# A third row buffer shared with the weight staging ring, row loads one chunk earlier, and DELTA, the start of the mixer, at 0.02 of a chunk in the place of 0.10

### What is the reference?

```python
h = rms_norm(x, norm1_g) * (1.0 + sc1) + sh1
proj = h @ w_in + b_in                       # 1024 -> 2304
q, k, v, gb, gc, xs = split(proj)
q, k = rope(q, positions), rope(k, positions)
y_attn = sliding_window_attention(q, k, v, sinks)   # window 128
y_conv = gc * causal_dwconv3(gb * xs, conv_w)
y = concat([rms_norm(y_attn), rms_norm(y_conv)])
x = x + g1 * (y @ w_o)                       # the mixer ends here
h = rms_norm(x, norm2_g) * (1.0 + sc2) + sh2
gate, val = split(h @ w_up)                  # 1024 -> 2 x 2816
f = silu(causal_dwconv3(gate, ffn_conv_w, ffn_conv_b)) * val
x = x + g2 * (f @ w_down)                    # 2816 -> 1024, the FFN
return rms_norm(x)
```

### Which lines change?

`stg` is no longer a buffer of its own but lies in a third row buffer, `xin[2]`. Chunk c uses buffer c mod 3. During the FFN of chunk c the rows of chunk c+2 are loaded (before: of chunk c+1), at steps 6 and 8 of the gate loop instead of 1 and 2, and they wait for the store of chunk c-1. The rows of chunk 2 are loaded in the second half of chunk 0's down projection, once the last weight piece has been cast. DELTA goes from 0.10 to 0.02.

```diff
-DELTA = 0.10
+DELTA = 0.02
 MSPAN = 0.84
@@ ffn_order
         if t < NJ:
             yield "gate", t
-        if t in (1, 2):
-            yield "ldx", t - 1
+        if c > 0 and t in (6, 8):
+            yield "ldx", t // 2 - 3
@@
             yield "dn", ph * NJ + j
+            if c == 0 and ph == 1 and j < 2 * DNB:
+                yield "ldx", j // DNB
@@ build_nc
-        xin = [sb(f"xin{i}", [128, 4, D]) for i in range(2)]
+        xin = [sb(f"xin{i}", [128, 4, D]) for i in range(3)]
-        stg = [sb(f"stg{i}", [128, D]) for i in range(NSG)]
+        stg = [xin[2][:, i, :] for i in range(NSG)]
@@ scalar, vector (gpsimd alike)
-                slot = c % 2
+                slot = c % 3
-                                e.wait_ge(d_x[slot][tt // 2], 16 * (c // 2))
+                                e.wait_ge(d_x[slot][tt // 2], 16 * ((c + 1) // 3))
-                slot = sK = c % 2
+                slot, sK = c % 3, c % 2
@@ sync
-                elif n == "ldx" and 0 < c < NCH - 1:
-                    e.wait_ge(d_out[(c + 1) % 2][i], 16 * ((c + 1) // 2))
-                    t0 = (c + 1) * T + i * 256
-                    e.dma_start(out=xin[(c + 1) % 2][:, i * 2:i * 2 + 2, :],
-                                in_=x_d[t0:t0 + 256, :].rearrange("(t p) d -> p t d", p=128)).then_inc(d_x[(c + 1) % 2][i], 16)
+                elif n == "ldx" and c + 2 < NCH:
+                    if c == 0:
+                        e.wait_ge(*cast(len(UNITS) - 1))
+                    else:
+                        e.wait_ge(d_out[(c - 1) % 3][i], 16 * ((c - 1) // 3 + 1))
+                    t0 = (c + 2) * T + i * 256
+                    e.dma_start(out=xin[(c + 2) % 3][:, i * 2:i * 2 + 2, :],
+                                in_=x_d[t0:t0 + 256, :].rearrange("(t p) d -> p t d", p=128)).then_inc(d_x[(c + 2) % 3][i], 16)
```

More of the change, by code:

```diff
@@ L386, in build_nc @@
         d_gfin = sem("d_gfin")
-        d_x = [[sem(f"d_x{i}{h}") for h in range(2)] for i in range(2)]
+        d_x = [[sem(f"d_x{i}{h}") for h in range(2)] for i in range(3)]
         d_xf = [[sem(f"d_xfirst{i}{h}") for h in range(2)] for i in range(2)]
-        d_out = [[sem(f"d_out{i}{h}") for h in range(2)] for i in range(2)]
+        d_out = [[sem(f"d_out{i}{h}") for h in range(2)] for i in range(3)]
         d_pos = sem("d_pos")
@@ L660, in _ @@
             for n, c, i in order:
-                slot = c % 2
+                slot = c % 3
                 if n == "st" and on_act(i):
                     wait_target(e, i)
-                    e.activation(out=target(i), in_=stg[i % NSG][:], func=AF.Copy).then_inc(s_casta, 1)
+                    e.activation(out=target(i), in_=stg[i % NSG], func=AF.Copy).then_inc(s_casta, 1)
                 elif n == "trig":
@@ L810, in _ @@
                             e.wait_ge(*freed(("g", 0, 1)))
-                        e.scalar_tensor_tensor(out=target(i), in0=stg[i % NSG][:], scalar=gcat[:, p:p + 1], in1=g_b[0],
+                        e.scalar_tensor_tensor(out=target(i), in0=stg[i % NSG], scalar=gcat[:, p:p + 1], in1=g_b[0],
                                                op0=ALU.mult, op1=ALU.mult).then_inc(s_castv, 1)
@@ L815, in _ @@
                             e.wait_ge(*freed(("g", 1, 1)))
-                        e.tensor_tensor(out=target(i), in0=stg[i % NSG][:], in1=g_b[1], op=ALU.mult).then_inc(s_castv, 1)
+                        e.tensor_tensor(out=target(i), in0=stg[i % NSG], in1=g_b[1], op=ALU.mult).then_inc(s_castv, 1)
                     else:
-                        e.tensor_copy(out=target(i), in_=stg[i % NSG][:]).then_inc(s_castv, 1)
+                        e.tensor_copy(out=target(i), in_=stg[i % NSG]).then_inc(s_castv, 1)
                 elif n == "gev":
@@ L1016, in _ @@
                         wait_target(e, i)
-                        e.tensor_copy(out=target(i), in_=stg[i % NSG][:]).then_inc(s_castp, 1)
+                        e.tensor_copy(out=target(i), in_=stg[i % NSG]).then_inc(s_castp, 1)
                     if kind == "wdn":
@@ L1078, in _ @@
                     e.dma_start(out=out_d[t0:t0 + 256, :].rearrange("(t p) d -> p t d", p=128),
-                                in_=xin[c % 2][:, i * 2:(i + 1) * 2, :]).then_inc(d_out[c % 2][i], 16)
-            for s in range(2):
+                                in_=xin[c % 3][:, i * 2:(i + 1) * 2, :]).then_inc(d_out[c % 3][i], 16)
+            for s in range(3):
                 for h in range(2):
                     if NCH > s:
-                        e.wait_ge(d_out[s][h], 16 * ((NCH - s + 1) // 2))
+                        e.wait_ge(d_out[s][h], 16 * ((NCH - s + 2) // 3))
         @block.sync
@@ L1113, in load_stage @@
             def load_stage(u):
-                e.dma_start(out=stg[u % NSG][:], in_=source(u)).then_inc(d_stg[u % NSG], 16)
+                e.dma_start(out=stg[u % NSG], in_=source(u)).then_inc(d_stg[u % NSG], 16)
             for half in range(2):
```

### What does the profiler show before the change?

The page is one execution under the profiler, slowest core; times in us unless marked ns, Lnnn a source line. Parts: engine busy times, 40 slices in busy tenths (PEclk is TensorE's granted clock), DMA queues, the critical chain, the costliest instruction groups (busy, mean ns, idle before and its releaser), DMA issues.

```text
span 3633.9 us, 51801 instructions; the slowest of 8 cores (3616.3 to 3633.9 us)
## 1 busy us (share of the span) xinstructions
PE 2952.3 (81%) x15588; PEld 1355.0 (37%) x15588; DVE 1692.4 (47%) x2824; ACT 1385.6 (38%) x2554; POOL 328.6 (9%) x773
## 2 busy tenths in 40 slices
PE   1537538989888898989888898988889897988887
PEld 1223213434434343434434343443434343443443
DVE  2423524535445454535445453545545454544543
ACT  3325214334253434434343433435343443435331
POOL 0002110000000001010010001000000101000000
PEclk9868869999999999999999999999999999999998
DMA  7668744434343433425343343434343342434333
GB/s 196 203 207 277 217 148 134 148 95 156 93 160 111 145 128 126 140 78 176 97 151 120 133 148 99 151 93 159 111 146 127 128 141 82 169 99 156 109 125 113
DMA packets 216265, 508.18 MB, mean 140 GB/s; under 512 B 24768, under 2 KB 115392, under 8 KB 216000
## 3 DMA queue, kind: packets, MB, share of 16 engines
q1 hardware_dynamic: 199792, 445.11, 38.2%
q0 software_dynamic: 16208, 59.78, 4.3%
HBM read 449.22 MB, written 55.57 MB: 139 GB/s over the span
## 4 chain that ended last, share of the span: by engine, by line
PE 60%; DVE 12%; issue 10%; ACT 8%; DMA 7%; POOL 1%; DVEq 1%; SPq 0%; ACTq 0%; POOLq 0%
PE ps L632 24%; PE ps L647 14%; PE ps L550 11%; PE ps L616 6%; ACT sb_pT L744 2%; ACT sb_hTf L714 2%; DMA sb_stg<-ada_w 2%; DVE sb_t L915 1%; PE ps L579 1%; DVE sb_a1b L972 1%; DVE sb_fT L983 1%; DMA sb_stg<-w_up_l 1%; DMA sb_wsu<-ws_bf 1%; PE ps L582 1%; DVE sb_pT L866 1%
## 5 line engine op out<-in xcount | busy, mean ns | idle before, releaser
L632 PE MATMUL ps<-sb_hTf,sb_wsu 128*128 128x512 bf16 x5632 | 1318.2, 389 | 259.9 <-ACT sb_hTf L714 138.3
L632 PEld LDWEIGHTS ps<-sb_hTf,sb_wsu 128*128 128x128 bf16 x5632 | 552.4, 100 | 963.3 <-issue 368.9
L647 PE MATMUL ps<-sb_wdn,sb_fT 128*128 128x512 bf16 x2816 | 665.9, 392 | 116.2 <-DMA sb_wdn<-wdn_bf 89.9
L972 DVE SCALAR_TENSOR_TENSOR sb_a1b<-ps,sb_fcw,sb_a1b 128x511 f32<-128x511 f32 x352 | 263.2, 748 | 564.8 <-ACT sb_gcar L772 564.6
L550 PE MATMUL ps<-sb_hTm,sb_wsi 128*128 128x512 bf16 x2176 | 498.6, 382 | 23.5 <-ACT sb_wsi L664 17.2
L647 PEld LDWEIGHTS ps<-sb_wdn,sb_fT 128*128 128x128 bf16 x2816 | 280.4, 100 | 474.4 <-issue 175.9
L768 ACT ACTIVATE sb_a1b<-ps,sb_fcb,sb_fcw 128x512 f32<-128x512 f32 x352 | 271.2, 770 | 302.5 <-PE ps L632 287.6
L550 PEld LDWEIGHTS ps<-sb_hTm,sb_wsi 128*128 128x128 bf16 x2176 | 213.5, 98 | 287.0 <-issue 36.4
L976 DVE SCALAR_TENSOR_TENSOR sb_a1b<-ps,sb_fcw,sb_a1b 128x510 f32<-128x510 f32 x352 | 263.4, 748 | 37.9 <-DVE sb_a1b L972 1.4
L778 ACT ACTIVATE sb_a1b<-sb_a1b 128x512 f32<-128x512 f32 x352 | 221.9, 630 | 64.6 <-POOL sb_a1b L1037 63.1
L983 DVE TENSOR_TENSOR sb_fT<-sb_a1b,ps 128x512 bf16<-128x512 f32 x352 | 237.7, 679 | 10.0 <-ACT sb_a1b L778 9.4
(11 more groups left out here) (121 smaller groups left out, 2291.4 us busy)
## 6 DMA issues: line engine op xcount, KB each, us to landing
sb_wsu<-ws_bf SPq DMA_DIRECT2D x330, 512.0 KB, 3.7
sb_wdn<-wdn_bf SPq DMA_DIRECT2D x704, 128.0 KB, 2.3
sb_wsi<-ws_bf SPq DMA_DIRECT2D x135, 512.0 KB, 4.6
sb_xin<-x SPq DMA_DIRECT2D x32, 1024.0 KB, 7.9
out<-sb_xin POOLq DMA_DIRECT2D x32, 1024.0 KB, 5.2
sb_stg<-ada_w SPq DMA_DIRECT2D x48, 512.0 KB, 6.0
sb_stg<-w_up_l SPq DMA_DIRECT2D x44, 512.0 KB, 8.2
ws_bf<-sb_wsu POOLq DMA_DIRECT2D x22, 512.0 KB, 8.7
```

The lines of the kernel that those rows point to most:

```text
L632: ins = e.matmul(p[:, :], lhsT=wsu[k % NWU][:, kc, off:off + 128], rhs=hTf[:, kc, :], start=kc == 0, stop=kc == 7)
L647: ins = e.matmul(ps[tt][:, :], lhsT=fT[:, j, tt * 128:(tt + 1) * 128], rhs=wdn[k % NWD], start=j == 0, stop=j == NJ - 1)
L972: e.scalar_tensor_tensor(out=a1[:, 1:T], in0=ps[b][:, 0:T - 1], scalar=fcw[:, i * 3 + 1:i * 3 + 2], in1=a1[:, 1:T], op0=ALU.mult, op1=ALU. ...
```

### What were the times without the change?

| | |
|---|---|
| time before, median of 3 runs | 3719.16 us (3639.59 to 3912.08) |
| the profiled execution | 3635.78 us, span of its slowest core 3633.9 us |
| from one chunk's row load to the next chunk's, chunks in the middle | 207.6 us |
| PE busy in such a stretch of 207.6 us | 181.8 to 183.2 us |
| DVE busy in it | 100.7 to 102.9 us |
| ACT busy in it | 81.8 to 84.7 us |
| one DVE pass of the gate's convolution (two per 128 columns) | 0.748 us |
| PE waiting for `wsu` pieces from DRAM, whole span | 24.2 us in 21 waits |

### What was expected?

PE was taken to bound a middle chunk, busy about 182 of 207.6 us. Losing 15 us against 16 gains about 1 us a chunk, 15 in all: 3620 us from the profiled 3635.78, between 3540 and 3730.

### What happened to the run time?

The kernel now needs 2.6% more time.

The change made the kernel slower: the ratio to the kernel before is 1.0265, 95% interval 1.0241 to 1.029. Without them it is about 3736 against 3639 us, 97 us more. The profiled execution took 3735.99 us with a span of 3734.0 us.

The account below looks back on a forecast made before the run.

Parts of the forecast that it names:

- The removed wait: Between down projection and next FFN: PE's 9.2 us wait per chunk for the mixer's last transposed rows goes, 138.3 us in all.
- The head of the chunk: From the down projection's end to PE's restart behind the first norm: 7.5 us idle twice, 15 us against 16 before.
- the forecast's three terms for it: First gate bank free some 12.7 us after the down projection: scaling starts 6.6 after squares, takes 4.87, first gate convolution 1.5.
- second idle time: Behind the first norm: rope angles precede the second convolution; head takes 14.4 us, PE's four groups 7, some 7.5 idle.
- a gain of about 1 us a chunk, 15 us in all: Whole chunk: 15 us lost after the change against 16 before, so about 1 us gained a chunk, 15 us in all.
- 1.8 us a chunk for matmuls at the lower clock: Old kernel, after the 9.2 us wait: first 56 matmuls take 14.16 us where 40 took 8.80, some 1.8 us extra.
- a term of 1.6 us: Up projection in the old kernel: PE waits about 1.6 us a chunk for its pieces; early loads stop holding up the queue.
- The named rival: Gate loop: rope steps join DVE's convolutions and products, 6 us more a chunk, 90 us, 3725 us; slower by over 2%: 0.18.

### Why was the prediction wrong?

**The outcome and its main cause.** The change made the kernel slower by 2.65 per cent, 97 us. The mixer's earlier start put the attention's first two score blocks ahead of the FFN's last two SiLUs on ACT. A table load stands wherever the scores' exponential follows a SiLU or a SiLU an exponential, so each chunk but the first has four more table loads of 1.283 us, 60 in all, and PE waits behind them in the attention. With four such loads a chunk put into the old kernel, each pair called for by a SiLU of one column and nothing moved, it became 2.0 per cent slower (interval 1.36 to 2.65). With SiLU in the place of the exponential, so that the softmax is left out and no table is exchanged, the changed kernel fell by 94 us and the old one by 35, so that some 59 of the 97 us hang on the further exchanges. What is left is PE running longer at the lower clock, told below. Holding the scores back until the last SiLU was done also took the 60 loads away, but gave back only 40 us, since the later attention brought waits of its own.

The Trainium skill, "ScalarE: Activation LUTs", section "Table sets: the hidden batching unit", says to batch activations by table set, not by function. The runs agree: undoing the batching is what cost the 59 us. For one load the section "What ACT_TABLE_LOAD costs" of that page of the Trainium skill gives the same 1283 ns. It adds a drain of 1380 ns to every switch. Here none is seen on either side of a load: one starts at 1581.78 us, 0.02 us behind the end of the exponential ahead of it, and its SiLU starts at 1583.07.

**The removed wait: right.** The forecast said that the 9.2 us which PE waits per chunk for the mixer's last transposed rows would go. They did: 138.3 us before, not in the list of waits after.

**The head of the chunk: right in kind.** The forecast said that nearly all of this comes back, because the final scaling stands on DVE ahead of the first gate convolution and the rope angles and squares stand ahead of the next ones: 7.5 us idle, then some 7.5 more, against 16 before. The timeline of the changed kernel (start us, us, engine, line, operation, count, [idle before <- releaser]), where L634 is the up projection and sb_a1b what the gate's convolution on DVE writes:

```profile
1651.02 5.34 PE L634 MATMUL ps<-sb_hTf,sb_wsu 128*128 128x512 bf16 x24
...
1663.98 5.67 PE L634 MATMUL ps<-sb_hTf,sb_wsu 128*128 128x512 bf16 x16 [7.62 <-DVE sb_a1b L978]
1670.16 3.61 PE L634 MATMUL ps<-sb_hTf,sb_wsu 128*128 128x512 bf16 x16 [0.51 <-DVE sb_a1b L978]
1678.55 5.22 PE L634 MATMUL ps<-sb_hTf,sb_wsu 128*128 128x512 bf16 x16 [4.78 <-DVE sb_a1b L978]
```

Three groups of eight, then 7.62 us, then 0.51 and 4.78 us: 12.9 us. The first gate bank came free 12.96 us after the down projection; the forecast's three terms for it, 6.6 us from the squares to the scaling, 4.87 for the scaling and 1.5 for the convolution, add up to 13.0, and not to the 12.7 that it gave. From that restart to the next behind the norm it took 14.57 us, where the forecast had 14.4. Its second idle time came out smaller (5.3 for 7.5 us) because the four groups in between ran partly at the lower clock and took 9.3 us in the place of 7. From the end of the down projection to the input projection PE was idle for 15.1 us in a middle chunk of the kernel before and for 12.4 in one of the changed kernel, so the head gained 2.7 us.

**The step that failed: "a gain of about 1 us a chunk, 15 us in all".** The sum ended at the first norm and took the rest of the chunk as unchanged, without a reason; so table loads on ACT and the attention stood in it at nothing. But a shift in a merged schedule moves every step of one stage against every step of the other, and the end of the gate loop met the attention. There, from the first score tile to the attention's end, PE's idle time went from 4.4 to 10.3 us in one chunk. The table loads account for the further wait for the scores (44.2 to 80.0 us over the span, and 19.4 with no exchange) and for a smaller part of the wait for the attention's rows (0.8 to 71.9, and 51.0 with no exchange); the rest of that one is the last SiLU standing behind the score tiles, loads or none. The source order alone would have shown it: in the order that `schedule` gives, all SiLUs of a chunk precede the scores down to a DELTA of 0.05, at 0.04 the first score block stands ahead of the last SiLU, and at 0.02 the first two stand ahead of the last two. No run timed a value in between.

**The clock, counted on one side only.** The sum charged the old kernel 1.8 us a chunk for matmuls at the lower clock behind the 9.2 us wait, and the new one nothing behind its two waits. The granted clock of the changed kernel, from the restart at 1664 us on (stretch, length, busy us (count) of PE, of its weight loads, of DVE, ACT and POOL, granted clock, DMA share, GB/s):

```profile
1664.00:1670.00 6.00, 5.65 (x16) 1.93 (x16) 5.14 (x11) 3.24 (x5) 0.22 (x1) 0.65 0.51 200
1670.00:1674.00 4.00, 3.61 (x16) 1.48 (x16) 0.61 (x2) 3.62 (x6) 0.78 (x2) 1.00 0.58 195
```

After 7.62 us of idling the clock is 0.65 over a stretch, so partly at 1.2 GHz, and sixteen matmuls take 5.65 us; a moment later, at the full 2.4 GHz, they take 3.61. The Trainium skill, "TensorE: Matmul & The Clock Gate", Part 1, says that an idle array falls to 1.2 GHz and a busy one returns to 2.4; the trace agrees. For the head's length this changed little: DVE and ACT set it, at 14.57 us against the 14.4 forecast. Over the span, PE is busy for 39.1 us more after the change. In the pair without table exchange, SiLU for the exponential in both kernels, it is 33.7 us more while idle time is equal (657.9 and 660.4 us). So this is what is left of the loss when the tables are taken out. By the clock records of the traces PE is busy at 1.2 GHz for 225 us before and 312 after the change, and for 208 and 283 us in the pair; with that time counted half, the 15588 matmuls come to 2835 to 2840 us in all four, so the longer busy time is time at the lower clock. Why there is more of it with the same idle time no run isolated; that it comes from where the idle stretches lie is not shown.

**The early loads: a term of 1.6 us that was worth nothing.** The waits for pieces of the up projection did go, but with the buffer and early loads alone the ratio is 1.0039 (0.9985 to 1.0092): these waits fell from 24.2 to 0.3 us, and the waits for DVE's convolutions and gate products (sb_a1b and sb_fT) grew by 13.9 and 12.6 us.

**The named rival had the time, not the reason.** The forecast's slow side was rope products crowding DVE in the gate loop, 6 us a chunk, 3725 us. Rope did move there, and PE's idle time between the first rope matmul and the first score tile rose by 2.3 us in one chunk (3.7 to 6.1), so it has a share, which no run isolated. But with no exchange of tables in either kernel, and the waits for the gate products still there (103.5 us for sb_fT), the changed kernel's PE was idle no longer than the old one's, and its span was 31.2 us longer, not 90. That the measured time lies near 3725 us is luck.

### What carries over to other kernels?

When two stages run interleaved on in-order engines, a shift of one is priced at every place where they meet, not only at the seam it was meant to mend: write down each engine's new order over a whole period first. On ACT, read that order for changes of function: where two stages need different tables, their steps should meet in blocks, since even an engine that is idle for 60 per cent, as ACT is here, puts each exchange in front of whoever waits for it. Price a wait with the slow matmuls that follow it, on both sides of the comparison: comparing PE's busy time for the same matmuls in two profiles shows what the clock has taken.

### What was not expected of the hardware?

Sixty table loads are 77 us of ACT's time, and the same 60 put into the old kernel, with 30 SiLUs of one column (6.1 us of ACT) to call for them, cost 63.0 us of span: 29.7 us of idle PE and 33.3 us of PE running longer on the same matmuls (busy for 2985.6 against 2952.3 us, at 1.2 GHz for 297 against 225). So there more than half of the price was paid in the clock and not in the waits themselves. That share is not general: taking every exchange between scores and gates out of the changed kernel gave back 98.9 us of span, 84.7 of them idle time and 14.2 busy time.
